# Projection of a hybrid decoder step: x turned between the halves of the key and value product, and the last 32 tokens' heads in a tile of their own

## The chip, the cores and the metric

The kernel runs on one core of a Trainium2 chip. What is measured is the device time of one launch in microseconds (us). A core has TensorE (matmuls, also used to transpose), VectorE, ScalarE, GpSimd and SyncE, which here issues the DMAs. Each engine works through its own list of instructions in order; semaphores hold an instruction back until another engine has got far enough. Profile names: PE is TensorE (PEld its weight loads), DVE VectorE, ACT ScalarE, POOL GpSimd, SP SyncE.

## What is computed

One inference step of a two-layer trunk: multi-head latent attention with a convolutional FFN, then an S5 state-space layer with another one, over 1024 prompt tokens and 8 x 4 sample tokens (1056 rows of 1024). The change touches only the projection ahead of attention. Cut to that, and to what a token needs:

```python
h = rmsnorm(x, attn_norm)
proj = h @ w_in                                   # 1024 -> 384 + 256 + 32
cq, ckv, kpe = proj[..., :384], proj[..., 384:640], proj[..., 640:]
q = (rmsnorm(cq, g_qlat) @ w_q_up).reshape(..., 8, 96)
q = rmsnorm(concat([q[..., :64], apply_rope(q[..., 64:])]), g_qn)
ckv, kpe = rmsnorm(ckv, g_kvlat), apply_rope(kpe)             # outputs, too
kv = (ckv @ w_kv_up).reshape(..., 8, 64 + 64)
k = rmsnorm(concat([kv[..., :64], broadcast(kpe)]), g_kn)
v = kv[..., 64:]
```

## The kernel before

The projection (`project`) is the first stage of the kernel; attention over the prompt begins when all its engines are through. It works in nine blocks: eight of 128 prompt tokens (0 to 7) and one of the 32 sample tokens (8, `NB` is 9; `rows_of` gives the rows). All is float32. For a block b:

- x is loaded (`load_x`, SP), turned by eight transposes (`turn_x`, TensorE, L244) into the PSUM tile `turn`, and copied to `xT` by ScalarE (`keep_xT`, L350). GpSimd copies it on to the residual.
- `latents` (L255): 16 products of x with `w_in` into `pj`. ScalarE copies them, scaled, to `proj` (`keep_proj`, L368) and makes their squares; VectorE norms them into `lat` and rotates the key part (`norm_latents`, the last instruction is L486, semaphore `l_done`). SP stores them.
- `turn_latents` (L266): five transposes of `lat` into `turn`; ScalarE copies them to `latT` (`keep_latT`, L361). This copy waits until the block before has used `latT` (`kv_done`).
- `queries` (L277) into `pq` and `keys_values` (L288) into `pkv`, which has two halves of 512 columns. ScalarE copies queries and keys to `qk` (`keep_qk`, L392 and L395), VectorE rotates (L503 to L509), puts the shared key part beside (L510, `qk_full`) and copies the values; ScalarE squares (`head_squares`, L401), VectorE sums (L516), ScalarE takes roots (`head_roots`, L413), VectorE scales (`scale_heads`, L525, `h_done`).
- `turn_heads` (L295) transposes the eight query heads into `turn`; ScalarE copies them to `qT` (`keep_qT`, L386); then the eight key heads, into `turn` again, which VectorE copies to `kT` (`keep_kT`, L495, `k_kept`).

`turn` is one tile, for x, latents, queries and keys in turn, and `qk` is one tile for all blocks. The work is staged over blocks: step i of TensorE takes, in this order, the latents of block i-1 turned, the product of block i, block i-2's queries turned, block i-1's queries, block i-2's keys turned, block i-1's keys and values, and the turn of x of block i+1. ScalarE and VectorE have orders of their own for a step. `staged` runs steps 0 to 2 written out, 3 to 6 in a loop, and 7 to 10 written out, with what falls outside the blocks left out. The order of everything is fixed by these lists. Step 9 also turns the key half of the weights `w_kv` into the free banks `pj` and `pq` (`turn_key_weights`, L305), for ScalarE to copy (`keep_key_weights`, L408). SP, after the last block's stores, issues three loads of gains and the 39 small loads of `EarlyInputs` for the S5 layer.

Of the kernel before, what the change touches and what calls it, by code (L numbers as in the profile page):

```python
# [79 lines left out]
def project(nc, io, resid, consts, keep):  # L80
# [4 lines left out]
    with ExitStack() as ctx:  # L85
# [27 lines left out]
        qk = sb("qk", [P, 2 * H, QKH])  # L113
        spare = keep["o_all"][:, :, :].rearrange("p b n -> p (b n)")[:, -(QL + KVL + 2 * H * ROPE):]
# [33 lines left out]
        q_done = sem("q_done")  # L148
        kv_done = sem("kv_done")
# [12 lines left out]
        k_kept = sem("k_kept")  # L162

# [6 lines left out]
        def _(sp):  # L170
# [37 lines left out]
            staged(sp, step, 1, NB - 2, NB)  # L208
# [4 lines left out]
            early.load(sp, io, s5_in)  # L213
            sp.wait_ge(s5_in, 16 * (early.loads + 3))
# [21 lines left out]
        def _(pe):  # L236
# [9 lines left out]

            def latents(b):
# [21 lines left out]
            def queries(b):  # L269
# [4 lines left out]
                wait_at_least(pe, qk_kept, b)  # L274
# [6 lines left out]
            def keys_values(b):  # L281
                n = rows_of(b)
                if isinstance(b, int) and b == 0:
                    pe.wait_ge(wkv_in, 16)
                wait_at_least(pe, v_kept, b)
                for h in range(2):
                    for k in range(2):
                        mm = nc.tensor.matmul(pkv[0:n, h, :], latT[:, 3 + k, 0:n], w_kv[:, k, h * 512:(h + 1) * 512],  # L288
                                              start=(k == 0), stop=(k == 1))
                mm.then_inc(kv_done, 1)  # L290

            def turn_heads(b, first, done):
                n = rows_of(b)
                for h in range(H):
                    mm = nc.tensor.transpose(turn[0:QKH, h, 0:n], qk[0:n, first + h, :], ident[0:n, 0:n])  # L295
# [12 lines left out]
            def step(i):  # L308
                if in_range(i, 1, NB):
                    turn_latents(i - 1, 1 if in_range(i, 0, NB) else 0)  # L310
                if in_range(i, 0, NB):
                    latents(i)
                ends = isinstance(i, int) and i == NB
                if ends:
                    queries(i - 1)
                    keys_values(i - 1)
                if in_range(i, 2, NB):
                    pe.wait_ge(h_done, i - 1)
                    wait_at_least(pe, k_kept, i - 2)
                    pe.wait_ge(l_kept, i if in_range(i, 1, NB) else i - 1)  # L320
# [2990 lines left out]
```

## Time and profile before

| | |
|---|---|
| time, median of 3 runs | 3085.6 us (3081.18 to 3086.36) |
| the profiled execution: time, span | 3082.6 us, 3080.8 us |
| TensorE busy over the span | 2943.2 us, 96% |
| VectorE, ScalarE, GpSimd busy | 1890.9 us (61%), 958.4 us (31%), 370.8 us (12%) |
| mean granted clock of TensorE | 0.974 |

Shares of busy time are means over many stages. The projection takes the first 223 us of the span. The granted clock is 1.00 at 2.4 GHz and 0.50 at 1.2 GHz. An idle time in the rows stands in brackets, with what ended it.

### The profile page before, as it was taken

To read this page: it belongs to the slowest core of one execution; us is meant where nothing else is said; L and a number is where in the kernel's file an instruction comes from. 1 tells how busy PE (TensorE), PEld (TensorE's weight loads), DVE (VectorE), ACT (ScalarE), POOL (GpSimd) and SP (SyncE) were. 2 spreads that over 40 slices of the span, in tenths; PEclk is the share of its full clock that TensorE was granted. 3 is DMA by queue.
4 is the path that set the end of the run, shared out by engine and by line. 5 is a ranking of instruction groups with operands and counts; after the bars stand their busy time and mean duration, and the time that the engine had idled before them with its cause. 6 is when DMAs were issued, how large, how long until landed. Compare 5 with 4: busy or idle time off the path is not lost. (4 is left out here: it accounts for less than half of the span.)

```text
span 3080.8 us, 54233 instructions
## 1 busy us (share of the span) xinstructions
PE 2943.2 (96%) x19232; PEld 2764.0 (90%) x19232; DVE 1890.9 (61%) x3655; ACT 958.4 (31%) x1611; POOL 370.8 (12%) x396
## 2 busy tenths in 40 slices
PE   8979989999998999999999989999989999999998
PEld 5647779989997899999999988989989999999998
DVE  3446767777775566666666666882246566666665
ACT  3434445555553322222222232222122222222221
POOL 1003200000000000000000017650000000000000
PEclk9989999999998999999999998999999999999999
DMA  3010012222221111111111124343111111111111
GB/s 111 28 22 2 35 52 80 75 76 70 75 75 37 41 49 42 52 43 48 41 54 41 34 78 111 81 107 123 49 58 49 42 41 54 41 48 42 53 35 69
DMA packets 262259, 174.34 MB, mean 57 GB/s; under 512 B 77977, under 2 KB 247658, under 8 KB 261818
## 3 DMA queue, kind: packets, MB, share of 16 engines
q1 hardware_dynamic: 261882, 171.85, 19.1%
q8 instruction: 102, 1.67, 0.2%
q14 instruction: 83, 0.68, 0.1%
q10 hardware_dynamic: 192, 0.13, 0.0%
HBM read 149.49 MB, written 22.29 MB: 56 GB/s over the span
## 5 line engine op out<-in xcount | busy, mean ns | idle before, releaser
L1650 PE MATMUL f_up<-h_hi,f_wu_hi 128*128 128x352 f32 x2112 | 460.4, 326 | 16.8 <-DVE h_lo L2164 15.1
L1650 PE MATMUL f_up<-h_hi,f_wu_lo 128*128 128x352 f32 x2112 | 457.5, 324 | 0.0
L1650 PE MATMUL f_up<-h_lo,f_wu_hi 128*128 128x352 f32 x2112 | 457.4, 325 | 0.0
L1650 PEld LDWEIGHTS f_up<-h_hi,f_wu_hi 128*128 128x128 f32 x2112 | 361.6, 190 | 18.0 <-issue 15.7
L1650 PEld LDWEIGHTS f_up<-h_hi,f_wu_lo 128*128 128x128 f32 x2112 | 364.6, 189 | 0.0
L1650 PEld LDWEIGHTS f_up<-h_lo,f_wu_hi 128*128 128x128 f32 x2112 | 361.1, 189 | 0.0
L2077 ACT ACTIVATE f_conv<-f_u_row,f_taps 128x1056 f32<-128x1056 f32 x88 | 111.8, 1270 | 754.5 <-DVE f_u_row L2194 754.5
L2263 DVE TENSOR_TENSOR resid<-resid,f_down 128x352 f32<-128x352 f32 x528 | 271.7, 519 | 110.9 <-PE f_down L2023 107.8
L2023 PE MATMUL f_down<-f_a_hi,f_wd_hi 128*128 (+1 forms) x960 | 318.2, 331 | 6.6 <-DVE resid L2263 5.9
L2023 PE MATMUL f_down<-f_a_hi,f_wd_lo 128*128 (+1 forms) x960 | 310.7, 324 | 0.0
L2023 PE MATMUL f_down<-f_a_lo,f_wd_hi 128*128 (+1 forms) x960 | 310.3, 323 | 0.0
L2194 DVE TENSOR_TENSOR f_u_row<-f_up,inv 128x1056 f32<-128x1056 f32 x88 | 110.6, 1256 | 310.0 <-PE f_up L1650 295.5
L1958 POOL TENSOR_TENSOR f_wd_lo<-raw,f_wd_hi 128x1024 fp32r<-128x1024 f32 x40 | 95.6, 2391 | 1304.9 <-ACT f_wd_hi L2068 1304.9
L2224 DVE SCALAR_TENSOR_TENSOR f_conv<-f_u_row,f_taps,f_conv 128x512 f32<-128x512 f32 x176 | 205.8, 1200 | 11.7 <-issue 2.7
L2023 PEld LDWEIGHTS f_down<-f_a_hi,f_wd_hi 128*128 128x128 f32 x960 | 181.0, 189 | 22.5 <-DVE resid L2263 15.0
L2210 DVE SCALAR_TENSOR_TENSOR f_conv<-f_u_row,f_taps,f_conv 128x512 f32<-128x512 f32 x176 | 129.1, 765 | 106.4 <-ACT f_u_new L2079 106.4
L2023 PEld LDWEIGHTS f_down<-f_a_lo,f_wd_hi 128*128 128x128 f32 x960 | 181.7, 189 | 0.0
L2023 PEld LDWEIGHTS f_down<-f_a_hi,f_wd_lo 128*128 128x128 f32 x960 | 181.2, 189 | 0.0
L1441 ACT ACTIVATE ca_sq<-ca_kn 128x512 f32<-128x512 f32 x256 | 152.0, 594 | 78.5 <-PE ca_kn L1351 78.5
L1554 DVE TENSOR_REDUCE ca_ssum<-ca_sq 128x8 f32<-128x512 f32 x256 | 173.7, 679 | 0.0
L1349 PE MATMUL ca_kn<-ca_wa_hi,ca_cT_hi 128*128 128x256 f32 x512 | 150.1, 307 | 9.5 <-DVE ca_scores L1553 8.9
L1351 PE MATMUL ca_kn<-ca_wb_hi,ca_cT_hi 128*128 128x288 f32 x512 | 141.5, 299 | 0.0
(428 smaller groups left out, 5609.1 us busy)
## 6 DMA issues: line engine op xcount, KB each, us to landing
f_wu<-ffn_w_up SPq DMA_DIRECT2D x86, 512.0 KB, 3.8
ca_cache<-cache_ckv SPq DMA_DIRECT2D x256, 128.0 KB, 2.0
raw<-ffn_w_down SPq DMA_DIRECT2D x44, 512.0 KB, 4.4
raw<-ssm_w_out SPq DMA_DIRECT2D x16, 512.0 KB, 3.9
s_spill<-resid SPq DMA_DIRECT2D x8, 528.0 KB, 10.9
s_u<-sm_ut SPq DMA_DIRECT2D x8, 528.0 KB, 2.7
resid<-s_spill SPq DMA_DIRECT2D x8, 528.0 KB, 8.3
pj_xb<-x_prompt SPq DMA_DIRECT2D x8, 512.0 KB, 3.6
```

Of the source, the lines that this page charges most:

```text
L1349: nc.tensor.matmul(kn[:, p % 2, 0, 0:HALF], c[:, p // 2 % 2, p % 2, k * P:(k + 1) * P], wa[:, k, :], start=(x == 0 and k == 0), stop=(x == ...
L1351: mm = nc.tensor.matmul(kn[:, p % 2, 1, 0:HALF + QC], c[:, p // 2 % 2, p % 2, k * P:(k + 1) * P], wb[:, s, k, :], start=(x == 0 and k == 0 ...
L1441: nc.scalar.activation(sq[:, p % 2, :].rearrange("p (a c) -> p a c", a=2), kn[:, p % 2, :, 0:HALF], ACT.Square).then_inc(sq_done, 1)
L1554: nc.vector.tensor_reduce(ssum[:, b % 2, p, :], sq[:, p % 2, :].rearrange("p (h d) -> p h d", h=H), AXX, ALU.add).then_inc(ss_done, 1)
L1650: mm = nc.tensor.matmul(out(c), w, x(c), start=(first and n == 0), stop=(last and n == 2))
L1958: nc.gpsimd.tensor_tensor(lo[:, jj, :], wd[:, :], hi[:, jj, :], ALU.subtract).then_inc(wd_lo_done, 1)
L2023: mm = nc.tensor.matmul(down[:, x % 2, 0:CH], w[:, jj, m * P:(m + 1) * P], a[:, chunk(c)], start=(jj == 0 and q == 0), stop=(jj == GJ - 1 ...
L2077: nc.scalar.activation(conv[:, half, :], u_row[:, half, 2:], ACT.Identity, bias=taps[:, 3, bass.ds(t, 1)], scale=taps[:, 2, bass.ds(t, 1)])
L2194: nc.vector.tensor_tensor(u_row[:, half, 2:].rearrange("p (c n) -> p c n", c=NCH), up[:, half, :, 0:CH], inv[:, :].rearrange("p (c n) -> p ...
L2210: nc.vector.scalar_tensor_tensor(out=c[:, own], in0=u_row[:, half, own.start + 1:own.stop + 1], scalar=w[1], in1=c[:, own], op0=ALU.mult, ...
L2224: nc.vector.scalar_tensor_tensor(out=c[:, own], in0=u_row[:, half, own], scalar=w[0], in1=c[:, own], op0=ALU.mult, op1=ALU.add)
L2263: nc.vector.tensor_tensor(cur, cur, down[:, x % 2, 0:CH], ALU.add).then_inc(added, 1)
```

## The change

- TensorE: `keys_values` is called in two halves, and x of the next block is turned between them. ScalarE's order puts the copy of this x behind the queries' copy and ahead of the keys' copy; `keep_qk` is split into `keep_queries` (with a semaphore `pq_kept` of its own, on which the next queries wait) and `keep_keys`.
- In step 1 the product of block 1 comes ahead of turning block 0's latents, and ScalarE copies x of block 1 ahead of block 0's latent squares.
- The first product takes both halves for each k, with the wait for the scaled weights once for each k.
- The sample block's heads get a tile `qk_s`, and `heads_of` picks the tile. The last steps are written out in `last_steps`: the sample's latents are turned between the halves of block 7's keys and values, its products follow at once, and the key weights are turned around block 7's queries. The last prompt block's `kT` copy goes from VectorE to ScalarE.
- SP issues the gains and early loads ahead of the sample block's stores.

```diff
@@ -111,6 +111,7 @@
         qk = sb("qk", [P, 2 * H, QKH])
...
         q_done = sem("q_done")
...
         k_kept = sem("k_kept")
+
+        def heads_of(b):
...
 
-            staged(sp, step, 1, NB - 2, NB)
+            step(0)
+            with sp.Fori(1, NB - 2) as i:
+                step(i)
+            step(NB - 2)
             with nc.allow_non_contiguous_dma(reason="small gain vectors"):
                 for n, src in enumerate((io["ffn_norm"][0:1], io["ffn_norm"][1:2], io["ssm_norm"])):
                     sp.dma_start(keep["gains"][:, n, :], src.rearrange("a (k p) -> p (a k)", p=P)).then_inc(s5_in, 16)
             early = EarlyInputs(keep["o_all"])
             early.load(sp, io, s5_in)
+            step(NB - 1)
             sp.wait_ge(s5_in, 16 * (early.loads + 3))
             sp.wait_ge(l_out, 32 * NB)
 
...
             def latents(b):
-                n = rows_of(b)
                 pe.wait_ge(x_kept, b + 1)
                 wait_at_least(pe, pj_kept, b)
-                for h in range(2):
+                if isinstance(b, int) and b == 0:
                     for k in range(KT):
-                        if isinstance(b, int) and b == 0 and h == 0:
-                            pe.wait_ge(w_scaled, k + 1)
-                        mm = nc.tensor.matmul(pj[0:n, h, 0:PROJ // 2], xT[:, k, 0:n],
-                                              w_in[:, k, h * PROJ // 2:(h + 1) * PROJ // 2],
-                                              start=(k == 0), stop=(k == KT - 1))
+                        pe.wait_ge(w_scaled, k + 1)
+                        for h in range(2):
+                            mm = latent(b, h, k)
+                else:
+                    for h in range(2):
+                        for k in range(KT):
+                            mm = latent(b, h, k)
                 mm.then_inc(pj_done, 1)
...
-                wait_at_least(pe, qk_kept, b)
+                wait_at_least(pe, pq_kept, b)
...
-            def keys_values(b):
+            def keys_values(b, h):
                 n = rows_of(b)
-                if isinstance(b, int) and b == 0:
-                    pe.wait_ge(wkv_in, 16)
-                wait_at_least(pe, v_kept, b)
-                for h in range(2):
-                    for k in range(2):
-                        mm = nc.tensor.matmul(pkv[0:n, h, :], latT[:, 3 + k, 0:n], w_kv[:, k, h * 512:(h + 1) * 512],
-                                              start=(k == 0), stop=(k == 1))
-                mm.then_inc(kv_done, 1)
+                if h == 0:
+                    if isinstance(b, int) and b == 0:
+                        pe.wait_ge(wkv_in, 16)
+                    wait_at_least(pe, v_kept, b)
+                for k in range(2):
+                    mm = nc.tensor.matmul(pkv[0:n, h, :], latT[:, 3 + k, 0:n], w_kv[:, k, h * 512:(h + 1) * 512],
+                                          start=(k == 0), stop=(k == 1))
+                if h == 1:
+                    mm.then_inc(kv_done, 1)
...
-            def turn_key_weights():
+            def turn_key_weights(k):
                 heads = w_kv[:, :, :].rearrange("p k (h d) -> p k h d", h=H)
-                pe.wait_ge(pj_kept, NB)
-                for k, bank in enumerate((pj, pq)):
-                    if k == 1:
-                        pe.wait_ge(qk_kept, NB)
-                    for h in range(H):
-                        mm = nc.tensor.transpose(bank[0:NOPE, h // 4, (h % 4) * P:(h % 4 + 1) * P], heads[:, k, h, 0:NOPE], ident[:, :])
-                    mm.then_inc(wk_turned, 1)
+                pe.wait_ge((pj_kept, pq_kept)[k], NB)
+                bank = (pj, pq)[k]
+                for h in range(H):
+                    mm = nc.tensor.transpose(bank[0:NOPE, h // 4, (h % 4) * P:(h % 4 + 1) * P], heads[:, k, h, 0:NOPE], ident[:, :])
+                mm.then_inc(wk_turned, 1)
+
+            def turn_queries(b):
+                pe.wait_ge(h_done, b + 1)
+                wait_at_least(pe, k_kept, b)
+                turn_heads(b, 0, q_turned)
+
+            def turn_keys(b):
+                pe.wait_ge(q_kept, b + 1)
+                turn_heads(b, H, k_turned)
 
             def step(i):
+                if in_range(i, 1, NB) and in_range(i, 2, NB):
+                    turn_latents(i - 1, 1)
+                latents(i)
+                if in_range(i, 1, NB) and not in_range(i, 2, NB):
+                    turn_latents(i - 1, 1)
+                if in_range(i, 2, NB):
+                    pe.wait_ge(l_kept, i)
+                    turn_queries(i - 2)
                 if in_range(i, 1, NB):
-                    turn_latents(i - 1, 1 if in_range(i, 0, NB) else 0)
-                if in_range(i, 0, NB):
-                    latents(i)
-                ends = isinstance(i, int) and i == NB
-                if ends:
-                    queries(i - 1)
-                    keys_values(i - 1)
-                if in_range(i, 2, NB):
-                    pe.wait_ge(h_done, i - 1)
-                    wait_at_least(pe, k_kept, i - 2)
-                    pe.wait_ge(l_kept, i if in_range(i, 1, NB) else i - 1)
-                    turn_heads(i - 2, 0, q_turned)
-                if in_range(i, 1, NB) and not ends:
                     queries(i - 1)
                 if in_range(i, 2, NB):
-                    pe.wait_ge(q_kept, i - 1)
-                    turn_heads(i - 2, H, k_turned)
-                if in_range(i, 1, NB) and not ends:
-                    keys_values(i - 1)
-                if ends:
-                    turn_key_weights()
-                if in_range(i, -1, NB):
-                    turn_x(i + 1)
+                    turn_keys(i - 2)
+                if in_range(i, 1, NB):
+                    keys_values(i - 1, 0)
+                turn_x(i + 1)
+                if in_range(i, 1, NB):
+                    keys_values(i - 1, 1)
+
+            def last_steps():
+                turn_latents(NB - 2, 1)
+                latents(NB - 1)
+                pe.wait_ge(l_kept, NB - 1)
+                turn_queries(NB - 3)
+                queries(NB - 2)
+                turn_keys(NB - 3)
+                keys_values(NB - 2, 0)
+                turn_latents(NB - 1, 0)
+                keys_values(NB - 2, 1)
+                queries(NB - 1)
+                keys_values(NB - 1, 0)
+                keys_values(NB - 1, 1)
+                turn_key_weights(0)
+                turn_queries(NB - 2)
+                turn_key_weights(1)
+                turn_keys(NB - 2)
+                turn_queries(NB - 1)
+                turn_keys(NB - 1)
 
             turn_x(0)
-            staged(pe, step, 3, NB - 2, NB + 2)
+            for i in range(3):
+                step(i)
+            with pe.Fori(3, NB - 2) as i:
+                step(i)
+            step(NB - 2)
+            last_steps()
...
-            def keep_qk(b):
+            def keep_queries(b):
                 n = rows_of(b)
                 act.wait_ge(q_done, b + 1)
-                wait_at_least(act, k_turned, b)
-                nc.scalar.activation(qk[0:n, 0:H, :].rearrange("p (a h) d -> p a (h d)", a=2), pq[0:n, :, 0:QL], ACT.Copy)
+                if n != TS:
+                    wait_at_least(act, k_turned, b)
+                nc.scalar.activation(heads_of(b)[0:n, 0:H, :].rearrange("p (a h) d -> p a (h d)", a=2), pq[0:n, :, 0:QL], ACT.Copy).then_inc(pq_kept, 1)
+
+            def keep_keys(b):
+                n = rows_of(b)
                 act.wait_ge(kv_done, b + 1)
                 kv = pkv[0:n, :, :].rearrange("p a (h d) -> p (a h) d", h=4)
-                nc.scalar.activation(qk[0:n, H:2 * H, 0:NOPE], kv[:, :, 0:NOPE], ACT.Copy).then_inc(qk_kept, 1)
+                nc.scalar.activation(heads_of(b)[0:n, H:2 * H, 0:NOPE], kv[:, :, 0:NOPE], ACT.Copy).then_inc(qk_kept, 1)
+
+            def keep_last_kT():
+                act.wait_ge(k_turned, NB - 1)
+                nc.scalar.activation(kT[:, :, TP - P:TP], turn[0:QKH, :, :], ACT.Copy).then_inc(k_kept, 1)
 
...
-            def keep_key_weights():
-                act.wait_ge(x_stored, NB)
-                for k, (dst, bank) in enumerate(zip(keep["wkT"], (pj, pq))):
-                    act.wait_ge(wk_turned, k + 1)
-                    nc.scalar.activation(dst[0:NOPE, 0:H * P].rearrange("p (a n) -> p a n", a=2), bank[0:NOPE, :, :], ACT.Copy).then_inc(wk_kept, 1)
+            def keep_key_weights(k):
+                if k == 0:
+                    act.wait_ge(x_stored, NB)
+                act.wait_ge(wk_turned, k + 1)
+                nc.scalar.activation(keep["wkT"][k][0:NOPE, 0:H * P].rearrange("p (a n) -> p a n", a=2), (pj, pq)[k][0:NOPE, :, :],
+                                     ACT.Copy).then_inc(wk_kept, 1)
 
...
             def step(i):
                 if in_range(i, 1, NB):
                     keep_latT(i - 1)
-                if in_range(i, 0, NB):
-                    keep_proj(i)
+                keep_proj(i)
                 if in_range(i, 2, NB):
                     keep_qT(i - 2)
-                if in_range(i, 0, NB):
-                    latent_squares(i)
+                if not in_range(i, 1, NB):
+                    keep_xT(i + 1)
+                latent_squares(i)
                 if in_range(i, 1, NB):
-                    keep_qk(i - 1)
-                if in_range(i, -1, NB):
+                    keep_queries(i - 1)
                     keep_xT(i + 1)
-                if in_range(i, 1, NB):
+                    keep_keys(i - 1)
                     head_squares(i - 1)
-                if isinstance(i, int) and i == NB:
-                    keep_key_weights()
-                if in_range(i, -1, NB):
-                    squares(i + 1)
+                squares(i + 1)
                 if in_range(i, 1, NB):
                     head_roots(i - 1)
-                if in_range(i, -1, NB):
-                    block_root(i + 1)
+                block_root(i + 1)
+
+            def last_steps():
+                keep_latT(NB - 2)
+                keep_proj(NB - 1)
+                keep_qT(NB - 3)
+                latent_squares(NB - 1)
+                keep_queries(NB - 2)
+                keep_latT(NB - 1)
+                keep_keys(NB - 2)
+                head_squares(NB - 2)
+                head_roots(NB - 2)
+                keep_queries(NB - 1)
+                keep_keys(NB - 1)
+                keep_key_weights(0)
+                keep_qT(NB - 2)
+                head_squares(NB - 1)
+                keep_key_weights(1)
+                keep_last_kT()
+                head_roots(NB - 1)
+                keep_qT(NB - 1)
 
...
-                qr = qk[0:n, 0:H, NOPE:]
+                qr = heads_of(b)[0:n, 0:H, NOPE:]
...
-                if in_range(i, 2, NB):
+                if in_range(i, 2, NB) and not (isinstance(i, int) and i == NB):
                     keep_kT(i - 2)
```

## Rows read from the trace of the kernel before

**Rows 1.** Windows, all engines, steady blocks: stretch, its length, busy us (instructions) each, clock.
```profile
100.00:150.00 50.00, 47.62 (x197) 30.87 (x196) 21.13 (x53) 21.96 (x40) 2.22 (x2) 1.00 0.09 30
```

**Rows 2.** Windows, TensorE alone: stretch, length, busy (matmuls), granted clock, DMA share, GB/s.
```profile
24.00:26.00 2.00, 0.00 (x0) 0.76 0.00 0
...
196.00:198.00 2.00, 0.00 (x0) 0.50 0.15 33
...
216.00:218.00 2.00, 0.00 (x0) 0.55 0.00 0
...
230.00:232.00 2.00, 2.00 (x10) 0.50 0.58 57
```

**Rows 3.** Waits of TensorE in the projection: us in total, times, longest.
```profile
PE pj_turn L295 <- DVE pj_qk L525: 6.3, 1, 6.3
PE pj_turn L266 <- ACT raw L350: 6.0, 5, 1.2
...
PE pj_turn L266 <- DVE pj_kpe L486: 4.5, 1, 4.5
...
PE pj_turn L266 <- issue: 1.7, 2, 1.2
```

**Rows 4.** Timeline of the first two blocks: start, us, engine, line, names, count, [idle before].
```profile
21.56 1.04 PE L244 MATMUL pj_turn<-ident,pj_xb 128*128 128x128 f32 x8
21.76 0.82 ACT L368 ACTIVATE pj_proj<-pj_pj,pj_stat 128x672 f32<-128x672 f32 x1 [6.50 <-PE pj_pj L255]
...
28.27 10.99 PE L255 MATMUL pj_pj<-pj_w_in,raw 128*128 128x336 f32 x32
...
39.09 4.03 PE L277 MATMUL pj_pq<-pj_w_q,pj_latT 128*128 128x384 f32 x12
```

**Rows 5.** Timeline of one steady block.
```profile
105.72 3.60 PE L288 MATMUL pj_pkv<-w_kv,pj_latT 128*128 128x512 f32 x8
...
106.04 1.22 DVE L495 COPY kT<-pj_turn 96x1024 f32 x1 [0.60 <-PE pj_turn L295]
...
108.72 0.14 PEld L244 LDWEIGHTS pj_turn<-ident,pj_xb 128*128 128x128 f32 x1 [0.24 <-issue]
109.15 1.04 PE L244 MATMUL pj_turn<-ident,pj_xb 128*128 128x128 f32 x8
...
109.35 0.60 ACT L395 ACTIVATE pj_qk<-pj_pkv 128x512 f32<-128x512 f32 x1 [2.57 <-PE pj_pkv L288]
...
110.23 1.02 ACT L350 ACTIVATE raw<-pj_turn 128x1024 f32<-128x1024 f32 x1 [0.27 <-PE pj_turn L244]
...
111.38 0.76 PE L266 MATMUL pj_turn<-ident,o_all 128*128 128x128 f32 x5 [1.19 <-ACT raw L350]
...
115.79 1.76 DVE L525 TENSOR_TENSOR pj_qk<-pj_qk,pj_stat_qk 128x1536 f32<-128x1536 f32 x1
...
121.02 1.04 PE L295 MATMUL pj_turn<-ident,pj_qk 128*96 128x128 f32 x8
```

**Rows 6.** Timeline of the end of the projection.
```profile
188.64 3.60 PE L288 MATMUL pj_pkv<-w_kv,pj_latT 128*128 128x512 f32 x8
...
192.28 0.60 ACT L395 ACTIVATE pj_qk<-pj_pkv 128x512 f32<-128x512 f32 x1 [2.57 <-PE pj_pkv L288]
...
198.49 6.04 PE L277 MATMUL pj_pq<-pj_w_q,pj_latT 128*32 128x384 f32 x12 [5.83 <-ACT pj_latT L361]
...
202.62 7.72 SPq L632 DMA_DIRECT2D o_all<-ssm_c_im  x16
...
204.37 3.60 PE L288 MATMUL pj_pkv<-w_kv,pj_latT 128*32 128x512 f32 x8
...
214.20 1.48 ACT L401 ACTIVATE pj_junk<-pj_qk 32x1536 f32<-32x1536 f32 x1 [1.57 <-DVE pj_qk L510]
...
220.09 0.84 PE L295 MATMUL pj_turn<-ident,pj_qk 32*96 32x32 f32 x8 [6.35 <-DVE pj_qk L525]
...
223.12 0.50 PE L669 MATMUL pa_scores<-ident,o_all 32*128 32x32 f32 x3 [0.78 <-PEq L85]
```

More of the change, by code:

```diff
@@ L113, in project @@
         qk = sb("qk", [P, 2 * H, QKH])
+        qk_s = sb("qk_s", [TS, 2 * H, QKH])
         spare = keep["o_all"][:, :, :].rearrange("p b n -> p (b n)")[:, -(QL + KVL + 2 * H * ROPE):]
@@ L148, in project @@
         q_done = sem("q_done")
+        pq_kept = sem("pq_kept")
         kv_done = sem("kv_done")
@@ L162, in project @@
         k_kept = sem("k_kept")
+        def heads_of(b):
+            return qk_s if rows_of(b) == TS else qk
         def cols(b):
@@ L245, in turn_x, with latent @@
                 mm.then_inc(x_turned, 1)
+            def latent(b, h, k):
+                n = rows_of(b)
+                return nc.tensor.matmul(pj[0:n, h, 0:PROJ // 2], xT[:, k, 0:n], w_in[:, k, h * PROJ // 2:(h + 1) * PROJ // 2],
+                                        start=(k == 0), stop=(k == KT - 1))
             def latents(b):
-                n = rows_of(b)
                 pe.wait_ge(x_kept, b + 1)
                 wait_at_least(pe, pj_kept, b)
-                for h in range(2):
+                if isinstance(b, int) and b == 0:
                     for k in range(KT):
-                        if isinstance(b, int) and b == 0 and h == 0:
-                            pe.wait_ge(w_scaled, k + 1)
-                        mm = nc.tensor.matmul(pj[0:n, h, 0:PROJ // 2], xT[:, k, 0:n],
-                                              w_in[:, k, h * PROJ // 2:(h + 1) * PROJ // 2],
-                                              start=(k == 0), stop=(k == KT - 1))
+                        pe.wait_ge(w_scaled, k + 1)
[5 more added lines that the diff above has]
+                            mm = latent(b, h, k)
                 mm.then_inc(pj_done, 1)
@@ L294, in turn_heads @@
                 for h in range(H):
-                    mm = nc.tensor.transpose(turn[0:QKH, h, 0:n], qk[0:n, first + h, :], ident[0:n, 0:n])
+                    mm = nc.tensor.transpose(turn[0:QKH, h, 0:n], heads_of(b)[0:n, first + h, :], ident[0:n, 0:n])
                 mm.then_inc(done, 1)
-            def turn_key_weights():
+            def turn_key_weights(k):
                 heads = w_kv[:, :, :].rearrange("p k (h d) -> p k h d", h=H)
-                pe.wait_ge(pj_kept, NB)
-                for k, bank in enumerate((pj, pq)):
-                    if k == 1:
-                        pe.wait_ge(qk_kept, NB)
-                    for h in range(H):
-                        mm = nc.tensor.transpose(bank[0:NOPE, h // 4, (h % 4) * P:(h % 4 + 1) * P], heads[:, k, h, 0:NOPE], ident[:, :])
-                    mm.then_inc(wk_turned, 1)
@@ L441, in _ @@
             block_root(0)
-            staged(act, step, 3, NB - 2, NB + 2)
+            for i in range(3):
+                step(i)
+            with act.Fori(3, NB - 2) as i:
+                step(i)
+            step(NB - 2)
+            last_steps()
         @block.vector
@@ L509, in norm_heads @@
                 nc.vector.tensor_tensor(qr, rtmp[0:n, 0, :, :], rtmp[0:n, 1, :, :], ALU.add)
[L510 removed]
+                nc.vector.tensor_copy(heads_of(b)[0:n, H:2 * H, NOPE:],
                                       kpe[0:n, 3:4, :].to_broadcast([n, H, ROPE])).then_inc(qk_full, 1)
@@ L524, in scale_heads @@
                 dve.drain()
-                nc.vector.tensor_tensor(qk[0:n, :, :], qk[0:n, :, :],
+                nc.vector.tensor_tensor(heads_of(b)[0:n, :, :], heads_of(b)[0:n, :, :],
                                         stat_qk[0:n, 2, :].unsqueeze(2).to_broadcast([n, 2 * H, QKH]), ALU.mult).then_inc(h_done, 1)
```

4 lines of the change are left out of this document (2 added, 2 removed).

## Prediction, made before the changed kernel was run

> **What bounds the kernel now.** I read the page first: TensorE is busy for nearly the whole span, and in the projection's steady blocks too, 47.6 of 50 us, where VectorE and ScalarE are busy for 21 and 22 [rows 1]. The change touches only the projection, the first 223 us of 3,081, so everything behind it can only start earlier or later; what the change is worth is the length of this one stage. Next I asked the view of waits for TensorE's idle time there [rows 3]. The reader is to see that the wait for the copy of the turned x comes back in block after block, 1.2 us each: five times under its own name, and one of the two put down to "issue" is the sixth, the other 0.5 us (the small sample block). The rest are single waits: 4.5 us for the first block's latents, 6.3 us for the last block's normed heads, and, in the timeline of the end [rows 6], 5.83 us for the sample block's turned latents. Together that is 24 us on the engine that sets the stage's length, and no other engine is near it. Then I read the order of work in the three places: the start [rows 4], one steady block [rows 5], the end [rows 6]. The granted clock [rows 2] came last: it falls to its lower level, 1.2 GHz, after a long idle stretch and returns to 2.4 GHz while TensorE works.
>
> **Start (block 0 and 1).** Before, TensorE ended turning x of block 1 at 21.56 + 1.04 = 22.60 and waited 4.5 us for block 0's latents [rows 3, 4], because step 1 began with turning them. Now step 1 begins with block 1's latents product, and ScalarE copies that x right behind the first projection copy, which ends at 21.76 + 0.82 = 22.58 [rows 4]. The copy, 1.02 us [rows 5], ends about 23.7, and the product can start at 23.8 where it started at 28.27. In a steady block, turning the latents and the product take 121.02 - 111.38 = 9.64 us [rows 5]. Here the turn comes last and its copy is exposed, about 1.0 us (five eighths of the 1.02 us copy, with two hand-overs of 0.1 to 0.2 us). So block 0's query product starts at 23.8 + 9.64 + 1.0 = 34.5 instead of 39.09 [rows 4]: **4.6 us saved**. Block 0's latents are late by the one copy moved ahead of their squares (28.1 instead of 27.1), which the product covers. Of the 4.6 us some 1.8 are the product at the higher clock: it took 39.09 - 28.27 = 10.82 before, and takes 9.64 less 0.6 to 0.76 for the turn in a steady block. Before, the clock fell within the idle stretch [rows 2]; an idle stretch of 1.2 us, as now, occurs in every steady block, where the granted clock stays at 1.00 [rows 1]. If it fell all the same, 2.8 us would be left. The Trainium skill, TensorE: Matmul & The Clock Gate, "Part 1: The HAM clock gate", says that the moments at which the clock may change follow a free-running grid that the kernel does not set; by that rule it is open where the clock falls, and the start would be worth 2.8 to 4.6 us. The trace speaks for the upper end: at least two such waits lie in the 50 us of [rows 1], and the clock there reads 1.00. Taking both halves of the first product for each k is put at nothing: by the waits of TensorE [rows 3] the scaling of the weights held up no matmul after the first, and the number of matmuls stays.
>
> **Steady blocks.** Before, x was turned at 109.15, the copy ran from 110.23 to 111.25, and the latents were turned at 111.38 [rows 5]: 2.23 us for work that lasts 0.9 to 1.04. Now the second half of the key and value product, 3.43 / 2 = 1.7 us, stands between turn and copy's end, and hides it. That gives 1.2 us a block by the wait, up to 1.36 by start to start. Six blocks and 0.5 us for the small one: 7.7 us. Two things can take some back.
>
> First, the turn of x writes where the keys were turned, so it waits for their copy on VectorE, which ends 106.04 + 1.22 = 107.26 [rows 5]. The first half ends at 105.72 + 1.7 = 107.4, so the wait is over just before it is needed; but the turn's first weight load goes out at 108.72, 0.43 us ahead of its matmul [rows 5], and now it can't go before the wait is over. I put this at 0 to 0.43 us a block and take 0.1, since the copy ends so near. Loop: **7.0 us saved**, between 5.1 and 8.7.
>
> Second, ScalarE's copy of the keys comes 2.1 us later against the next step, because the product ends directly before the latents are turned. From that copy to the normed heads it takes 115.79 + 1.76 - 109.35 = 8.2 us, and the next step wants them at 121.02 [rows 5]. Before, the slack was 3.5 us; it is now about 1.2 us (the copy starts 0.2 us after the latents' turn instead of 2.03 us ahead of it, so the heads are there at 8.4 of 9.64 us). Positive, so nothing is charged. Behind that wait stand all of TensorE's later products, so each us beyond it would cost a us a block.
>
> **End.** Count from the start of block 7's key and value product (188.64) [rows 6]. Before, the next stage's first transposes came at 223.12, 34.5 us later. Now: half one until 1.7, the sample's latents turned until 2.3 (five transposes, 0.76 when full [rows 5]), half two until 4.0 to 4.2. The copy of these latents overwrites what half two reads, so it waits for it: the sample's queries start at about 4.6, where they started at 9.85. At the higher clock they take 4.03 us [rows 4] instead of the 5.88 us up to 204.37 [rows 6]; before, the clock was down after that wait, at 0.50 from 196 us [rows 2]. Keys and values run from 8.6 to 12.1, the first key weights to 13.0. Block 7's head chain starts with its key copy at 4.6 (3.64 before), so its heads are ready at 12.8 and fit behind the key weights. ScalarE then has the sample's keys (to 12.9), one key-weight copy (about 1.0, like the x copy), the query copy (about 1.1) and the sample's squares from 15.2, which in the row of before start at 214.20, 25.6 us in. Behind them come, on ScalarE, the second key-weight copy and the last key copy, which ends near 18.9, just when the roots are due (the sample's scaled heads came 5.89 us after the squares, the roots some 3.5): I charge 0.2 us. The last heads are turned at 15.2 + 5.9 + 0.2 = 21.3, the next stage begins 223.12 - 220.09 = 3.0 us later, at 24.3. **10.2 us saved**; I put the uncertainty of this chain at 7 to 11.
>
> The 39 early loads on SP's queue, which ended at 202.62 + 7.72 = 210.3 [rows 6], now go ahead of the sample's stores and behind block 7's. They start a block earlier, need the same 20 us of issue with three small ones (sixteen take 7.72), and end about 20 us before the stage does; the sample's stores behind them too. The cover is the sample block itself; without it SP's queue would end the stage.
>
> **Sum.** 4.6 + 7.0 + 10.2 = 21.8 us off 3082.6 us, the time of the profiled execution (span 3080.8): 3060.8. That execution is 3.0 us under the median of the runs, which themselves spread over 5 us; between the two I predict **3062**.
>
> **Rivals.**
> - *Heads become the bound of the loop.* If the chain of 8.2 us grows by more than the 1.2 us of slack, each step waits for it, and the loop's 7.0 us are given back: 3068. The closeness speaks for it; against it, ScalarE and VectorE are under half busy there [rows 1]. 0.12.
> - *The end stays serial.* The sample's work remains queued behind block 7's on ScalarE, and only start and loop are won: 3082.6 - 11.6 = 3071. For it speaks that ScalarE works in order and gets more to do; against it, in ScalarE's new list the latent copy stands ahead of block 7's key copy and head squares. 0.07.
> - *The clock.* Attention's first stretch began at the lower clock, and 230 to 240 us was there again [rows 2]. TensorE is still idle for about 5 us before the last heads, so the start stays slow; but where the second dip falls may change: about 10 us at half rate, so 5 us either way, 3057 or 3067. The rows give no cause for the second dip, whose stretch has no idle time, so neither way is likelier: 0.06 each.
> - *Nothing comes of it*: the turn of x waits for the key copy as long as it waited afterwards, and the end stays serial; 3078 with the start alone, still a gain at the edge of what shows. 0.03.
> - *Slower.* One mechanism: the heads' chain. At the turn of the queries TensorE would have to wait (21.8 + 6.2) / 7 = 4 us in each of seven blocks, that is a chain of 13.4 us instead of 8.2; from there on the kernel is slower than 3092. No row shows such a wait. 0.02.
>
> The forecast itself has 0.64. Its own range is 3058 to 3066, the whole range, with the loop's rival, one clock case and most of the serial end, **3055 to 3070**. A measurement of this kernel can tell about 0.2% (6.2 us) from no change: faster 0.94, same 0.04, slower 0.02.
>
> **What would show it.** Right: no wait of 1.2 us between x's turn and the latents' turn; block 1's latents product at 24 us, at 2.4 GHz; queries of the sample block within 1 us of the second half; the first row of attention near 201 us. Wrong: TensorE waiting at the turn of queries for VectorE's scaling (first rival), a wait of the x turn for the key copy of over 0.3 us, the sample's squares later than 16 us after block 7's key product began.

## The result

The changed kernel took 3051.18 us (median of 4 runs, 3049.42 to 3053.78), the kernel before in the same comparison 3085.98 us (4 runs, 3081.18 to 3086.61): ratio 0.9889, 95% interval 0.9874 to 0.9903. That is 34.8 us, where 24 were forecast, and 4 us below the forecast's range. The profiled execution took 3053.8 us, span 3051.9, so the two profiles differ by 28.9 us only.

TensorE's waits in the projection, changed kernel (us in total, times, longest):

```profile
PE pj_turn L311 <- DVE pj_qk_s L595: 4.6, 1, 4.6
...
PE pj_pq L292 <- ACT pj_latT L402: 1.3, 2, 0.9
PE pj_pj L258 <- ACT raw L391: 1.1, 1, 1.1
```

The repeated wait for the x copy and the 4.5 us of [rows 3] are gone, 6.3 us have become 4.6, the 5.83 us [rows 6] half a us. What is new is small: 0.9 us for the copy of block 0's turned latents, and 1.1 us once for x of block 1.

Timeline of its first two blocks, which answers to [rows 4]:

```profile
20.83 1.04 PE L253 MATMUL pj_turn<-ident,pj_xb 128*128 128x128 f32 x8
...
22.98 9.31 PE L258 MATMUL pj_pj<-pj_w_in,raw 128*128 128x336 f32 x32 [1.11 <-ACT raw L391]
...
32.12 0.71 PE L281 MATMUL pj_turn<-ident,o_all 128*128 128x128 f32 x5
...
33.72 4.11 PE L292 MATMUL pj_pq<-pj_w_q,pj_latT 128*128 128x384 f32 x12 [0.88 <-ACT pj_latT L402]
```

The product of block 1 starts 1.11 us after the turn's end and runs at 2.4 GHz (clock 1.00 from 24 us, below): from its start to the next instruction's it takes 9.1 us instead of 10.8.

One of its steady blocks, which answers to [rows 5]:

```profile
96.22 1.88 PE L303 MATMUL pj_pkv<-w_kv,pj_latT 128*128 128x512 f32 x4
...
96.55 1.22 DVE L565 COPY kT<-pj_turn 96x1024 f32 x1 [0.59 <-PE pj_turn L311]
...
97.89 0.85 PEld L253 LDWEIGHTS pj_turn<-ident,pj_xb 128*128 128x128 f32 x8 [0.61 <-issue]
97.94 1.04 PE L253 MATMUL pj_turn<-ident,pj_xb 128*128 128x128 f32 x8
...
98.82 1.88 PE L303 MATMUL pj_pkv<-w_kv,pj_latT 128*128 128x512 f32 x4
99.02 1.02 ACT L391 ACTIVATE raw<-pj_turn 128x1024 f32<-128x1024 f32 x1 [1.72 <-PE pj_turn L253]
...
100.54 0.71 PE L281 MATMUL pj_turn<-ident,o_all 128*128 128x128 f32 x5
...
100.74 0.60 ACT L440 ACTIVATE pj_qk<-pj_pkv 128x512 f32<-128x512 f32 x1 [0.69 <-PE pj_pkv L303]
...
107.17 1.76 DVE L595 TENSOR_TENSOR pj_qk<-pj_qk,pj_stat_qk 128x1536 f32<-128x1536 f32 x1
...
110.12 1.04 PE L311 MATMUL pj_turn<-ident,pj_qk 128*96 128x128 f32 x8
```

The turn of x (97.94) stands between the halves, the copy runs beside the second half, and the latents are turned 4.32 us after the first half's start instead of 5.66. VectorE's key copy ends at 97.77, the turn's first weight load goes out at 97.89, and its matmul follows 0.05 us later: exactly where the first half ends, so holding back the load costs nothing here. The heads are ready at 107.17 + 1.76 = 108.93, the next turn of queries comes at 110.12: slack 1.2 us, as worked out.

The end, which answers to [rows 6]:

```profile
174.48 1.88 PE L303 MATMUL pj_pkv<-w_kv,pj_latT 128*128 128x512 f32 x4
...
176.29 0.49 PE L281 MATMUL pj_turn<-ident,o_all 32*128 32x32 f32 x5
...
176.72 1.98 PE L303 MATMUL pj_pkv<-w_kv,pj_latT 128*128 128x512 f32 x4
...
178.80 0.30 ACT L402 ACTIVATE pj_latT<-pj_turn 128x160 f32<-128x160 f32 x1 [3.24 <-PE pj_pkv L303]
...
179.15 4.06 PE L292 MATMUL pj_pq<-pj_w_q,pj_latT 128*32 128x384 f32 x12 [0.45 <-ACT pj_latT L402]
...
183.05 3.60 PE L303 MATMUL pj_pkv<-w_kv,pj_latT 128*32 128x512 f32 x8
...
189.65 1.47 ACT L450 ACTIVATE pj_junk<-pj_qk_s 32x1536 f32<-32x1536 f32 x1
...
195.53 0.84 PE L311 MATMUL pj_turn<-ident,pj_qk_s 32*96 32x32 f32 x8 [4.65 <-DVE pj_qk_s L595]
...
198.56 0.50 PE L739 MATMUL pa_scores<-ident,o_all 32*128 32x32 f32 x3 [0.78 <-PEq L85]
```

The sample's latents are copied behind half two, its queries begin at 179.15, 4.67 us after the key product's start (4.6 was forecast); attention begins at 198.56.

TensorE's granted clock (stretch, its length, busy us and matmuls, clock), which answers to [rows 2]:

```profile
24.00:26.00 2.00, 2.00 (x9) 1.00 0.00 0
...
194.00:196.00 2.00, 0.47 (x6) 0.56 0.00 0
...
208.00:210.00 2.00, 2.00 (x10) 0.50 0.00 0
...
216.00:220.00 4.00, 4.00 (x15) 0.73 0.00 0
```

It stays up at the start, falls in the wait for the last heads, and attention's first 20 us run at 1.2 GHz, in this profile longer without a break than before.

### The profile page after: what moved, and what is told of

It is laid out like the page before. It is cut to its first block and busy times, and to the rows that moved or that the text cites. A ratio compares the mean times of both kernels' runs of the same rounds, so it can differ in the third digit from the quotient of the medians.

```text
span 3051.9 us, 54232 instructions
## 1 busy us (share of the span) xinstructions
PE 2930.2 (96%) x19232; PEld 2754.6 (90%) x19232; DVE 1888.3 (62%) x3654; ACT 958.9 (31%) x1612; POOL 371.0 (12%) x396
## 5 line engine op out<-in xcount | busy, mean ns | idle before, releaser
L1421 PE MATMUL ca_kn<-ca_wb_lo,ca_cT_hi 128*128 128x288 f32 x512 | 141.3, 298 | 0.0
## 6 DMA issues: line engine op xcount, KB each, us to landing
s_spill<-resid SPq DMA_DIRECT2D x8, 528.0 KB, 10.4
```

What stands on the lines that cost most here:

```text
L1421: mm = nc.tensor.matmul(kn[:, p % 2, 1, 0:HALF + QC], c[:, p // 2 % 2, p % 2, k * P:(k + 1) * P], wb[:, s, k, :], start=(x == 0 and k == 0 ...
```

## The experiments

Each kernel's profile gives the projection from the turn of block 1's x to attention's first row (the stretch ahead of that turn varies from run to run), and "behind", the span from attention's first row on. The column after it says how much of "behind" ran at 1.2 GHz, by the trace's clock.

| kernel | turn of x 1 | attention's first row | between | behind | of it at 1.2 GHz | median us (runs) |
|---|---|---|---|---|---|---|
| before | 21.56 | 223.12 | 201.6 | 2857.7 | 137 | 3085.98 (4) |
| before, second profile | 21.71 | 223.05 | 201.3 | 2861.9 | 135 | 3086.78 (1) |
| changed | 20.83 | 198.56 | 177.7 | 2853.4 | 126 | 3051.18 (4) |
| changed, again | 20.95 | 198.69 | 177.7 | 2844.1 | 100 | 3054.25 (6) |
| changed, third | 22.02 | 199.76 | 177.7 | 2855.3 | 125 | 3053.14 (6) |
| loop undone | 21.20 | 207.79 | 186.6 | 2852.5 | 122 | 3059.61 (6) |
| start undone | 21.05 | 202.04 | 181.0 | 2857.2 | 130 | 3060.94 (6) |
| end undone | 21.44 | 209.42 | 188.0 | 2840.8 | 93 | 3062.26 (12) |
| early loads behind | 22.18 | 200.17 | 178.0 | 2848.3 | 107 | 3053.92 (6) |
| later by memsets | 47.66 | 225.40 | 177.7 | 2863.8 | 140 | 3085.23 (12) |
| wait filled | 22.28 | 199.44 | 177.2 | 2864.9 | 147 | 3064.21 (7) |
| halves apart | 22.17 | 199.89 | 177.7 | 2851.8 | 118 | 3053.46 (1) |
| squares first | 21.22 | 199.18 | 178.0 | 2851.4 | 124 | 3056.68 (6) |
| squares and roots first | 20.87 | 197.81 | 176.9 | 2848.1 | 107 | 3055.59 (6) |

**One part undone at a time.** All from the changed kernel.

```diff
                     keys_values(i - 1, 0)
+                    keys_values(i - 1, 1)
                 turn_x(i + 1)
-                if in_range(i, 1, NB):
-                    keys_values(i - 1, 1)
...
+                    keep_keys(i - 1)
                     keep_xT(i + 1)
-                    keep_keys(i - 1)
```

> The changed kernel with x turned behind both halves again, and copied behind the keys' copy. Theory of parts (each part is worth what it takes off the projection, and what the changed kernel gained behind it stays): the projection is 8.8 us longer than in the changed kernel (207 instead of 198.6 us), the time 3060. Rival (the some 10 us gained behind the projection hang on this part): 3070.

The projection is 8.9 us longer. The wait is back (view of waits):

```profile
PE pj_turn L281 <- ACT raw L390: 6.0, 5, 1.2
```

From block 0's queries to block 7's key product it is 149.63 us, as in the kernel before (149.55), and the other parts stay as in the changed kernel within 0.01 us. The time, 3059.61, is the theory's 3060, but its runs alone spread over 9 us.

```diff
-                if in_range(i, 1, NB) and in_range(i, 2, NB):
+                if in_range(i, 1, NB):
                     turn_latents(i - 1, 1)
                 latents(i)
-                if in_range(i, 1, NB) and not in_range(i, 2, NB):
-                    turn_latents(i - 1, 1)
```
(and on ScalarE `latent_squares(0)` ahead of `keep_xT(1)`)

> The changed kernel with the first block's latents turned ahead of the second block's product again, and x of block 1 copied behind the squares. Theory of parts: the projection is 4.6 to 5.4 us longer (204 us), the time 3056. Rival (the gain behind the projection hangs on the start): 3066.

Only 3.3 us longer. So the expected 4.6 to 5.4 were not reached. The timeline shows the wait, 3.84 us, and the product long again, 10.7 us to the queries (37.27). It begins 5.48 us after x was turned, though, and 28.27 - 21.56 = 6.71 us in the kernel before [rows 4]:

```profile
25.93 0.77 PE L281 MATMUL pj_turn<-ident,o_all 128*128 128x128 f32 x5 [3.84 <-DVE pj_kpe L554]
...
26.53 10.90 PE L258 MATMUL pj_pj<-pj_w_in,raw 128*128 128x336 f32 x32
```

The two instructions of VectorE that norm block 0's latents account for 1.07 us of the difference, of which an earlier step of VectorE gives back 0.36 (0.64 us here, 0.28 there). Timeline of the kernel before, first profile:

```profile
24.53 0.98 DVE L476 TENSOR_SCALAR o_all<-pj_proj,pj_stat 128x384 f32<-128x384 f32 x1
25.43 1.11 DVE L477 SCALAR_TENSOR_TENSOR o_all<-pj_proj,pj_stat,pj_g_kv 128x256 f32<-128x256 f32 x1
```

and of this kernel:

```profile
24.38 0.55 DVE L544 TENSOR_SCALAR o_all<-pj_proj,pj_stat 128x384 f32<-128x384 f32 x1
24.86 0.47 DVE L545 SCALAR_TENSOR_TENSOR o_all<-pj_proj,pj_stat,pj_g_kv 128x256 f32<-128x256 f32 x1
```

The rest is the turn of the latents, which takes 0.60 us to the product's start here and 1.13 there, at the lower clock [rows 2]. In the second profile of the kernel before the two took 0.56 and 0.47 us as well and the product began 5.64 us after the turn, so this difference lies between runs and not in the edit; what makes the two instructions longer in some runs is not shown. The time, 3060.94, lies between theory and rival and its six runs (3050.97 to 3063.78) decide nothing.

```diff
+                keys_values(NB - 2, 1)
                 turn_latents(NB - 1, 0)
-                keys_values(NB - 2, 1)
...
-                keep_latT(NB - 1)
                 keep_keys(NB - 2)
                 head_squares(NB - 2)
                 head_roots(NB - 2)
+                keep_latT(NB - 1)
...
-            return qk_s if rows_of(b) == TS else qk
+            return qk
```
(with the rest of the old order of the last steps, and SP's)

> The changed kernel with the old end: one tile for all heads, the sample block's latents turned behind block 7's keys and values and copied behind its head squares, key weights last, the last key copy on VectorE, early loads behind the sample's stores. Theory of parts: the projection is 10.4 us longer (209 us), the time 3062. Rival (the gain behind the projection comes from how the stage ends, as the granted clock at the start of attention depends on it): 3072.

10.3 us longer, and both waits are there again (timeline):

```profile
184.96 5.87 PE L292 MATMUL pj_pq<-pj_w_q,pj_latT 128*32 128x384 f32 x12 [5.83 <-ACT pj_latT L402]
...
206.38 0.85 PE L311 MATMUL pj_turn<-ident,pj_qk 32*96 32x32 f32 x8 [6.83 <-DVE pj_qk L593]
...
209.42 0.50 PE L737 MATMUL pa_scores<-ident,o_all 32*128 32x32 f32 x3 [0.78 <-PEq L85]
```

The time, 3062.26 (12 runs, 3051.40 to 3076.46), is the theory's 3062. "Behind" is the shortest of all, 2840.8, with the least time at 1.2 GHz, so the rival, by which the new end is what shortens the later stages, falls.

```diff
             step(NB - 2)
+            step(NB - 1)
...
             early.load(sp, io, s5_in)
-            step(NB - 1)
```

> The changed kernel with only the three gains and 39 early loads issued behind the sample block's stores again. The sample's latents are there at 174 us and the issues take some 21 us, so the last lands near 198, where the stage ends. Theory (the end of the projection is set by the heads' chain): projection within 1 us, time 3051 to 3052. Rival (SP's queue now sets the end): the first row of attention 1 to 4 us later, 3052 to 3055.

0.3 us longer. SP's last issues end at 198.3, and TensorE is idle for 1.03 us ahead of attention instead of 0.78 (timeline):

```profile
190.47 7.82 SPq L702 DMA_DIRECT2D o_all<-ssm_c_im  x16
...
200.17 0.50 PE L739 MATMUL pa_scores<-ident,o_all 32*128 32x32 f32 x3 [1.03 <-PEq L85]
```

That is within the theory's 1 us and under the rival's 1 to 4: the moved loads just stop being covered. In the changed kernel they are hidden; their move is worth a quarter of a us.

**Where the other 10 us came from.** The changed kernel and the kernel before were run again.

> The changed kernel itself, beside more runs of the kernel before. Theory of chance (the projection gives 24 to 25 us, and the some 10 us on top came from the few runs of the first comparison: TensorE's clock falls at other places behind the projection in each run): median 23 to 27 us under the median of the runs of before made beside it, and both spread over 10 us and more. Rival (the later stages gain too): 33 to 36 us under it.

> The kernel before itself, for a second profile. Theory of chance: its stages behind the projection are as long as in the profiles of the changed kernel, give or take what the clock does (attention 200 to 203 us, the cache 547 to 552, the S5 stage 430 to 439), its projection 222 to 225 us. Rival (the later stages gain from the change): each of them longer than in the changed kernel, by some 10 us in all.

> The changed kernel itself once more. Theory of chance: with these runs too its median is 20 to 27 us under that of the kernel before in the runs beside it, and behind the projection a profile shows 2840 to 2865 us. Rival (the first comparison was right): 33 us and more under it.

3054.25 against 3076.41 (18 runs), ratio 0.9937 (0.9915 to 0.9958); and 3053.14 against 3082.52 (11 runs), ratio 0.991 (0.9884 to 0.9936): 22 and 29 us by the medians, one just under, one 2 us over what chance was expected to give, and both under the rival's 33. In the second profile of before the S5 stage took 443.6 us, more than the 430 to 439 expected; the projection, attention (201.1) and the cache (551.6) lay within their bounds. All runs, on several chips (4, 11 and 15; that of the first comparison is not known), together: 16 of the changed kernel have a mean of 3053.2 us (3043.6 to 3064.4), 61 of the kernel before 3078.6 us (3064.5 to 3091.4). The difference, **25.4 us**, is uncertain by some 3.6 us (twice the root of 6.5^2/16 + 5.9^2/61, from the spreads of the runs), and the projection's 24.6 us lie in it; without the first comparison it is 24.3 us. The first four runs of before were from the upper part of its spread.

The rival was a further gain of 10 us in the later stages. "Behind" alone does not refute it: it is 2857.7 and 2861.9 in two profiles of before, and 2844.1 to 2855.3 in three of the changed kernel. But the time at 1.2 GHz differs with it. If half of that time is taken off, 2789.0 to 2794.6 us are left in all fourteen profiles, 2789.0 and 2794.6 of them in the two of before: "behind" varies by 24 us, and by under 6 without the clock. The runs say the same. Span times mean granted clock, which is the span less half of the time at 1.2 GHz, is 3006.7 us in the 57 runs of before with a clock on record (standard deviation 2.0, that of their spans 5.9) and 2990.4 in the 16 of the changed kernel (2.2, of their spans 6.5): 16.3 us apart, uncertain by 1.2. The projection alone gives as much: of its 24.6 us, half of the time at 1.2 GHz that went with it (20.6 us before, 4.3 after) is 8.2, which leaves 16.4. So nothing was gained behind it, and the rival falls.

Why the same instructions take 2841 or 2865 us shows best in the S5 stage. From its first product to the next FFN's, the changed kernel run again (one row of the windows, columns as above):

```profile
1810.39:2240.47 430.08, 404.13 (x2974) 0.97 0.35 97
```

and the same 2974 matmuls in the kernel with the wait filled:

```profile
1811.90:2258.18 446.28, 418.50 (x2974) 0.93 0.34 94
```

16.2 us longer, 14.4 of them as busy time, at a mean clock of 0.93 instead of 0.97. By the clock in the two traces 61 us against 27 ran at the lower level; half of the 33 us more is 17.

```diff
+                        for _ in range(24):
+                            nc.gpsimd.memset(resid[:, 0, 0:TP], 0.0)
+                            pool.drain()
                 project(nc, io, resid, consts, keep)
```

> The changed kernel with some 25 us of nothing but GpSimd memsets, over columns of the residual that are written later, ahead of the projection, so that attention begins about where it began before the change. Theory of chance: the whole kernel is later by just what these memsets last, at the level of the kernel before within 3 us. Rival (the later stages gain because they run at other times): the gain behind the projection is lost, and the time is some 10 us above the changed kernel's plus the memsets.

The projection is 26.7 us later and not 0.1 us longer or shorter. The time, 3085.23 (12 runs from 3070.96 to 3090.97), is 31 us above the changed kernel, between what the two theories gave; against before, ratio 1.0023 (1.0008 to 1.0038), which is 9 us and not the 3 of the theory, of which 2.3 us are attention's later beginning. By the times alone this run decides little: the spread is as large as what it should tell apart. With the clock taken out it decides: span times clock is 3017.1 us in the mean of its 12 runs, 26.7 above the changed kernel's 2990.4 and uncertain by some 2, which is the delay and nothing else. The rival, 10 us more, falls.

```diff
                 turn_keys(NB - 2)
+                pe.wait_ge(qk_kept, NB)
+                for _ in range(40):
+                    nc.tensor.transpose(pkv[:, 0, 0:P], ident[:, :], ident[:, :])
```

> The changed kernel with 40 transposes into a free bank while TensorE waits 4.6 us for the last heads; they add work that nobody reads. Theory (the idle stretch lowers the clock for the start of attention): the clock stays at 1.00 up to attention's start, the projection within 0.5 us, attention 2 to 5 us shorter, the time 2 to 5 us less. Rival (the small products of attention's start lower it anyway): the clock falls within its first 10 us, attention within 1 us, the same time.

The clock stays up through the wait, and falls at 200.4 us, in attention's beginning, where TensorE is busy (windows):

```profile
192.00:194.00 2.00, 2.00 (x21) 1.00 0.00 0
...
200.00:202.00 2.00, 1.95 (x12) 0.60 0.16 18
...
210.00:214.00 4.00, 4.00 (x12) 0.50 0.00 0
```

The projection is 0.6 us shorter, attention (202.1 us) no shorter than in the changed kernel (199.5 to 203.2): the rival holds. The 4.6 us of idle time ahead of attention are not needed for its slow start. Neither theory had the time, 3064.21 (six of seven runs above 3061), 10 us above the changed kernel's. Span times clock is 2992.4, only 2 us more, so most of it is again time at 1.2 GHz, which the profile shows behind the projection; whether the added work has to do with that is open.

**Two small ones.**

```diff
-                if isinstance(b, int) and b == 0:
+                for h in range(2):
                     for k in range(KT):
-                        pe.wait_ge(w_scaled, k + 1)
-                        for h in range(2):
-                            mm = latent(b, h, k)
...
+                        if isinstance(b, int) and b == 0 and h == 0:
+                            pe.wait_ge(w_scaled, k + 1)
+                        mm = latent(b, h, k)
```

> The changed kernel with the first product's halves one after the other again. Theory (the order of the first product is worth nothing): that product begins at 10.1 to 10.3 and ends within the 20.8 to 22.3 us that the profiles show anyway, as the clock rises sooner or later, and the rest of the projection is as long as before, 177.7. Rival: it waits for scaled weights less in one order, and the product's length lies outside these bounds.

The product ends at 22.17 us, within the bounds, and the projection is 177.7: in this one profile the edit is worth nothing that shows, as put.

```diff
-                keep_qT(NB - 2)
                 head_squares(NB - 1)
+                keep_qT(NB - 2)
```

> The changed kernel with ScalarE squaring the sample's heads ahead of copying block 7's queries, not behind. Theory (the end hangs on the sample's heads, which wait 0.85 us on ScalarE): from the turn of block 1's x to attention's first row 176.9 us instead of the 177.7 of three profiles; in the time, whose runs spread over 20 us, nothing can be seen of it. Rival (the late query copy now holds up the last key turn and its copy): 177.7 or more.

178.0: not shorter. The timeline shows a form of the rival: the sums are there at 192.7, but the roots (193.80) stand behind the last key copy (192.88), which waits for the late turn of the keys.

```profile
189.23 1.48 ACT L450 ACTIVATE pj_junk<-pj_qk_s 32x1536 f32<-32x1536 f32 x1
...
191.77 1.08 PE L311 MATMUL pj_turn<-ident,pj_qk 128*96 128x128 f32 x8 [1.99 <-ACT qT L427]
192.56 0.16 DVE L588 TENSOR_SCALAR pj_stat_qk<-pj_stat_qk 32x16 f32<-32x16 f32 x1
192.88 1.02 ACT L444 ACTIVATE kT<-pj_turn 96x1024 f32<-96x1024 f32 x1 [0.26 <-PE pj_turn L311]
193.80 0.20 ACT L463 ACTIVATE pj_stat_qk<-pj_stat_qk 32x16 f32<-32x16 f32 x1
...
199.18 0.50 PE L739 MATMUL pa_scores<-ident,o_all 32*128 32x32 f32 x3 [0.78 <-PEq L85]
```

```diff
-                keep_last_kT()
                 head_roots(NB - 1)
+                keep_last_kT()
```

> As the kernel with the squares first, and the sample's roots on ScalarE ahead of the last key copy too. Theory (in the kernel with the squares first, the 0.85 us were lost because the roots stood behind that copy, which waits for the late key turn): from the turn of block 1's x to attention's first row 176.9 us. Rival (something else holds the end): 177.7 or more. In the time, again, nothing can be seen of it.

176.9, as expected: the roots come at 192.42, ahead of the copy.

```profile
188.89 1.48 ACT L450 ACTIVATE pj_junk<-pj_qk_s 32x1536 f32<-32x1536 f32 x1
...
192.42 0.21 ACT L463 ACTIVATE pj_stat_qk<-pj_stat_qk 32x16 f32<-32x16 f32 x1
192.54 1.02 ACT L444 ACTIVATE kT<-pj_turn 96x1024 f32<-96x1024 f32 x1
...
197.81 0.50 PE L739 MATMUL pa_scores<-ident,o_all 32*128 32x32 f32 x3 [0.78 <-PEq L85]
```

This is the shortest projection of all, 0.8 us under the changed kernel's; in the time it can't be seen.

## Why the prediction was wrong

The time lay below the range, and the mechanism of the projection was right. The terms of the sum, by the rows of both kernels:

| part | forecast | measured |
|---|---|---|
| start: turn of x 1 to block 0's queries | 4.6 | 17.53 - 12.89 = 4.6 |
| loop: from there to block 7's key product | 7.0 | 149.55 - 140.76 = 8.8 |
| end: from there to attention | 10.2 | 34.48 - 24.08 = 10.4 |
| first product, put at nothing | 0 | 21.56 - 20.83 = 0.7 |
| sum | 21.8 | 24.6 |

- *Start*: right against the profile it was worked out from, the clock included. That profile was a long one: against the second profile of before it is 17.02 - 12.89 = 4.1 us, and the start undone alone cost 3.3. The loop (149.55) is the same in both profiles of before, the end 0.3 us longer in the second, so the two second profiles give 24.4 us in all.
- *Loop*: the term was mis-sized by 1.8 us. Both things said to take some back cost nothing: the held-back load (0.05 us between load and matmul) and the heads' lateness (slack 1.2 us, as worked out). What is won is the start-to-start figure, 1.34 us from product to latents' turn, and not the wait of 1.2; a whole steady block fell from 20.92 to 19.52 us, and 8.8 is just above the upper bound of 8.7.
- *End*: right to 0.2 us; the order of what is late next was right too (key weights cover block 7's heads; ScalarE holds the sample's).
- *First product*: its order is worth nothing that shows (22.17 us undone); in ten profiles with the new order the turn behind it began between 20.83 and 22.28, so the 0.7 us lie within what varies from run to run. Its weight loads go out 0.56 us apart at first and closer from 14.75 us on before, from 13.06 in the changed kernel; that this is the clock is likely but not shown, as the clock's rows read 1.00 there.
- **The step that failed is the last one of the sum**: "That execution is 3.0 us under the median of the runs, which themselves spread over 5 us; between the two I predict 3062." Three runs were taken for the spread of the kernel. Its 61 runs go from 3064.5 to 3091.4 with a mean of 3078.6, 7 us under the three's median; less 21.8 that is 3057, inside the range. Of the 10.8 us between 3062 and the measured time, 5 are this starting point, not quite 4 that the change brings 25.4 us in the mean and not 21.8, and 2 the changed kernel's own four runs, which lie under the mean of its 16. What put the first runs of before so high is not shown: of these only the profiled execution has its clock on record, 0.974, near the lower end of the 57 later ones (0.973 to 0.982).
- *The clock's rival* had the right cause and the wrong place and size. It was priced as one dip of 5 us at attention's start. The dips in all later stages move, 93 to 147 us at 1.2 GHz behind the projection in the profiles, and the S5 stage alone ranged from 429.8 to 447.1 us. That a measurement can tell 6.2 us from no change was wrong for the same reason. What decides where the clock falls in a run stays open; no kernel here could set it.
- The other rivals (heads as the loop's bound, a serial end, nothing, slower) did not occur.

## What to carry to other kernels

Where an in-order engine produces something, waits for another engine's copy of it and goes on with the copy, cut an independent product that is already in the list in two and put the first step between its halves. What it brought here is the start-to-start time, with 1.2 us of slack left in the engines behind it. Judge such a change by the stage in the profile: two pairs of traces gave 24.6 and 24.4 us, while the total of the same program varied by more than that. Before a total is forecast, its spread has to be known from more than three runs; and where runs differ in granted clock, compare span times clock as well, which here varied by 2 us from run to run where the span varied by 6.

## What was not expected of the hardware

- The kernel before varied by 27 us (3064.5 to 3091.4, 0.9%) over 61 runs on several chips, and by up to 24 us within one comparison. Time and granted clock go together: the correlation is -0.94 over its 57 runs with a clock on record.
- The part behind the projection varied by 24 us between kernels in which it is the same, and by under 6 us once half of its time at 1.2 GHz is taken off; in the S5 stage a difference of 16.2 us goes with 33 us more at 1.2 GHz.
- In the kernel with the wait filled the clock fell at 200.4 us although TensorE's longest idle stretch since 189 us was the 0.78 us ahead of attention; in the steady blocks before, with 1.2 us of idle time each [rows 3], it stayed up [rows 1].
